# One weight slot for the compressed keys and values, and VectorE writes the shifted copy

### What is the reference?

```
proj = h @ w_in                       # (256, D_IN); kc and vc are 128 columns each: 2 groups x 64
k_cmp, v_cmp, cmp_end = compress_kv(heads(kc, 2), heads(vc, 2), cmp_pos, cmp_w1, cmp_w2)
```

### Which lines change?

The slots `("kc",)` and `("vc",)` become one, `("kvc",)`: its first 128 columns are the keys (2 groups x 64), its second 128 the values, none of them doubled. One job takes the place of two, with `ngO`, `cT` and `rope` each one place earlier in the list. VectorE writes all of `kc2` from the one bank: for keys and values and each group, the low half, and the high half shifted by a token, each 64 partitions x 256 (or 255) elements. The last token of the high half isn't written any more (no window reads it). VectorE's two remainders between `kc` and `vc` and ScalarE's two roundings go with the slot.

```diff
-    s += [("fk", i) for i in range(2)] + [("kk",), ("kc",), ("vc",)] + [("fv", i) for i in range(2)] + [("vv",)]
+    s += [("fk", i) for i in range(2)] + [("kk",), ("kvc",)] + [("fv", i) for i in range(2)] + [("vv",)]
...
-    job(("kc",), "bank_taken_dve")
-    job(("vc",), "bank_taken_dve")
+    job(("kvc",), "bank_taken_dve")
...
-            over, normed, picked = (2 * SLOT_AT[key] + NR for key in (("up", 3), ("fk", 1), ("kc",)))
+            over, normed, picked = (2 * SLOT_AT[key] + NR for key in (("up", 3), ("fk", 1), ("kvc",)))
...
-            proj_T(("kc",), ("kc",))
-            proj_T(("vc",), ("vc",))
+            proj_T(("kvc",), ("kvc",))
...
-            pieces(6)
+            pieces(4)
             act.wait_ge(S("x_rstd"), 3)
...
-            def compressed_input(j, name):
-
-
-                b = got(dve, name).rearrange("p (k t) -> p k t", k=2)
+            def compressed_input():
+
+                b = got(dve, ("kvc",)).rearrange("p (j t) -> p j t", j=2)
                 low, high = slice(0, HD), slice(HD, P)
-                tt(kc2[low, j, :, :], b[low], rows(b, low), ALU.mult)
-                tt(kc2[high, j, :, T - 1:T], b[high, :, T - 1:T], root_T[high, T - 1:T].unsqueeze(1).to_broadcast([HD, 2, 1]),
-                   ALU.mult)
-                link(tt(kc2[high, j, :, 0:T - 1], b[high, :, 1:T], root_T[high, 1:T].unsqueeze(1).to_broadcast([HD, 2, T - 1]),
-                        ALU.mult), "bank_taken_dve")
+                for j in range(2):
+                    for g, src in enumerate((low, high)):
+                        tt(kc2[low, j, g, :], b[src, j], root_T[src], ALU.mult)
+                        ins = tt(kc2[high, j, g, 0:T - 1], b[src, j, 1:T], root_T[src, 1:T], ALU.mult)
+                link(ins, "bank_taken_dve")
 
             pieces(2)
-            compressed_input(0, ("kc",))
-            pieces(2)
-            compressed_input(1, ("vc",))
+            compressed_input()
...
-        if kind in ("kc", "vc"):
-            return chunked(w2, doubled(Q_KC if kind == "kc" else Q_VC))
+        if kind == "kvc":
+            return chunked(w2, span(Q_KC))
```

More of the change, by code:

```diff
@@ L2619, in layout @@
     queries = np.concatenate([np.concatenate([span(Q_FQ + P * n, P), Q_NQ + both[P * n:P * n + P]]) for n in range(NQ)])
-    def doubled(at):
-        return np.concatenate([span(at + HD * g, HD) for g in (0, 0, 1, 1)])
     up = f["w_ffn_in"][0]
@@ L2634, in slot @@
         v = slot_rows(key)
-        return blocks(v) if key[0] in ("T1", "ck", "cq", "up", "fk", "kk", "kc", "vc") else v
+        return blocks(v) if key[0] in ("T1", "ck", "cq", "up", "fk", "kk", "kvc") else v
     def slot_rows(key):
```

### Where does the old version spend its time?

One profiled execution on the slowest core, in us unless ns is written; L12 is line 12 of the kernel. 1 busy time (PEld: TensorE's weight loads), 2 busy tenths in 40 slices (PEclk: granted clock), 3 DMA queues, 4 the chain that ended last, 5 costly groups with the idle time before them and its releaser, 6 DMA issues.

```text
span 679.1 us, 10967 instructions; the slowest of 8 cores (673.9 to 679.1 us)
## 1 busy us (share of the span) xinstructions
PE 591.8 (87%) x4260; PEld 484.5 (71%) x4260; DVE 428.3 (63%) x790; ACT 328.1 (48%) x587; POOL 38.4 (6%) x52
## 2 busy tenths in 40 slices
PE   2899999999988889999999999899999672677674
PEld 2799999998778679999999888699876331222221
DVE  3468677897676497888888744566814229643433
ACT  5587542385576585656666633556335311211112
POOL 1000000000000000000000000010000004232320
PEclk9999999999989989999999999999999967555555
DMA  8764666526344147987655565356799994999994
GB/s 254 242 172 130 184 183 168 143 64 198 108 159 145 60 122 238 290 298 260 200 182 178 182 217 187 105 180 235 238 296 329 337 320 158 329 342 337 335 344 164
DMA packets 36415, 146.20 MB, mean 215 GB/s; under 512 B 3976, under 2 KB 5256, under 8 KB 32140
## 3 DMA queue, kind: packets, MB, share of 16 engines
q1 hardware_dynamic: 28512, 103.99, 48.6%
q0 software_dynamic: 4752, 33.56, 14.6%
q10 hardware_dynamic: 3100, 7.95, 4.0%
HBM read 145.35 MB, written 1.19 MB: 216 GB/s over the span
## 4 chain that ended last, share of the span: by engine, by line
PE 65%; DMA 16%; DVE 10%; ACT 5%; issue 4%; SPq 0%; ACTq 0%; DVEq 0%; POOLq 0%
PE ring L626 11%; PE ring L630 11%; PE ring L629 11%; DMA sb_experts<-experts,sb_area 10%; PE acc L626 5%; PE acc L630 5%; PE acc L629 5%; DMA sb_whole<-wstream 3%; DMA sb_area<-mem 2%; PE acc L802 2%; PE ring L952 2%; PE ring L1351 1%; PE acc L1331 1%; PE ring L894 1%; PE acc L674 1%
## 5 line engine op out<-in xcount | busy, mean ns | idle before, releaser
L1416 ACT ACTIVATE sb_halves<-sb_raw 128x1024 fp32r<-128x1024 f32 x134 | 139.4, 1059 | 118.2 <-PE ring L626 64.3
L1921 DVE TENSOR_TENSOR sb_halves<-sb_raw,sb_halves 128x1024 fp32r<-128x1024 f32 x134 | 159.9, 1223 | 45.6 <-ACT sb_halves L1416 43.7
L626 PE MATMUL ring<-sb_XH,sb_halves 128*128 128x256 f32 x568 | 162.0, 285 | 3.8 <-DVE sb_halves L1921 3.6
L629 PE MATMUL ring<-sb_XL,sb_halves 128*128 128x256 f32 x568 | 160.8, 283 | 0.0
L630 PE MATMUL ring<-sb_XH,sb_halves 128*128 128x256 f32 x568 | 160.7, 283 | 0.0
L626 PEld LDWEIGHTS ring<-sb_XH,sb_halves 128*128 128x128 f32 x568 | 109.0, 192 | 6.5 <-issue 6.1
L629 PEld LDWEIGHTS ring<-sb_XL,sb_halves 128*128 128x128 f32 x568 | 109.0, 192 | 0.0
L630 PEld LDWEIGHTS ring<-sb_XH,sb_halves 128*128 128x128 f32 x568 | 109.0, 192 | 0.0
L1331 PE MATMUL acc<-sb_xrows,sb_row_hot 64*128 64x512 f32 x64 | 37.7, 689 | 34.1 <-DVE sb_area L2501 33.1
L2501 DVE SCALAR_TENSOR_TENSOR sb_area<-sb_experts,acc 128x1024 f32<-128x1024 f32 x28 | 34.1, 1221 | 45.8 <-DMA sb_experts<-experts,sb_area 42.9
L1331 PEld LDWEIGHTS acc<-sb_xrows,sb_row_hot 64*128 64x128 f32 x64 | 15.6, 301 | 59.9 <-DVE sb_area L2501 42.8
(11 more groups left out here) (407 smaller groups left out, 1017.7 us busy)
## 6 DMA issues: line engine op xcount, KB each, us to landing
sb_raw<-wstream SPq DMA_DIRECT2D x134, 512.0 KB, 5.0
sb_area<-wstream SPq DMA_DIRECT2D x36, 512.0 KB, 12.6
sb_whole<-wstream SPq DMA_DIRECT2D x24, 512.0 KB, 15.2
sb_area<-gains ACTq DMA_DIRECT2D x3, 512.0 KB, 7.9
sb_area<-consts SPq DMA_DIRECT2D x1, 1510.0 KB, 20.0
sb_area<-mem ACTq DMA_DIRECT2D x1, 1024.0 KB, 15.0
relvec<-relrow ACTq DMA_DIRECT2D x1, 1024.0 KB
sb_keys<-keys ACTq DMA_DIRECT2D x1, 1024.0 KB, 10.3
```

The source lines that it names most:

```text
L626: ins = mm(out, w[0], x[0], start=first, stop=False)
L629: mm(out, w[0], x[1], start=False, stop=False)
L1416: A(hi[:, r, :], raw[:, r, :], ACT.Copy).then_inc(S("hi_ready"), 1)
L1921: tt(lo[:, r, :], raw[:, r, :], hi[:, r, :].bitcast(F32), ALU.subtract).then_inc(S("lo_ready"), 1)
```

### How fast was the old version?

| what | value |
|---|---|
| time, three runs | 682.02, 680.87, 681.95 us; median 681.95 us |
| profiled execution, slowest core (2) | span 679.1 us (no other time is given for it) |
| the other cores' spans | 673.9 to 678.6 us |
| TensorE products, weight loads | busy 87%, 71% |
| VectorE, ScalarE, GpSimd | busy 63%, 48%, 6% |
| DMA | 146.20 MB, mean 215 GB/s |

### Did it help?

The edit hardly moved the run time (-0.33%).

The changed kernel takes 0.9967 of the time of the kernel before (95% interval 0.9953 to 0.9980): 2.2 us less, 1.4 to 3.2. Two more comparisons gave 0.9973 (0.9956 to 0.9990) and 0.9968 (0.9955 to 0.9981). In the runs compared, the median is 679.85 us against 681.98.

The account below looks back on a forecast made before the run. The chain was 65% TensorE, 16% transfers, 10% VectorE, with a long transfer run deciding the end. 679.1 - 4.1 = 675.0 profiled, plus 2.85 to the median: 677.9 us; own range 677.0 to 678.8, whole range 676.4 to 680.3.

Parts of the forecast that it names:

- Eight held operations: VectorE's copy of `kvc`: eight operations, each held until earlier ones are done, 0.43 us apiece, 3.44 us in all.
- Rival C: The eight copy operations cost as much as 64x512 ones, 5.6 us, giving 680.2; or overlap, 2.75 us, giving 677.2; chance 0.07.
- `fv` 3.8 us earlier: TensorE's first `fv` product, behind VectorE's copy, starts at 478.26 instead of 482.06, after 2.6 us of idling.
- No piece late: TensorE waits for no piece of `fv` or `vv`; both run as before, 3.8 us earlier.
- The fourth load 4.4 us earlier: Fourth load of the long run of transfers, issued behind the last `vv` remainder, which ends at 486.0, 4.4 us earlier.
- B: TensorE at half clock for 3.4 us behind the longer gap, losing 1.7 us in `fv`: 679.6 us; chance 0.15.
- The transfers move with their gates: The long run of transfers starts when its loads are released, 4.1 us earlier; its bytes and rate stay.
- D: The run of transfers, full from 494, does not move whatever TensorE does: 681.95 us; chance 0.06.
- E: Slower than before: the clock stays low behind the gap; 694 us if through `fv` and `vv`; chance 0.04.

Follow-up runs that it names:

- `vv` first: The changed kernel with `vv`'s slot and job put between `kvc` and `ngO`, ahead of `fv`: 0.9914 of the time of the kernel before.

### Why was the prediction right or wrong?

- **Eight held operations.** 3.44 us worked out, 3.48 measured. Starts lie 0.43 us apart, and with four operations 0.70, each behind the end of the one before. The rule of the Trainium skill (VectorE: DVE Perf Modes, section on two Vector instructions with no wait between them), that an output in another quadrant holds the instruction, agrees; no run had operations of this size that stay in one half, so what the hold costs here was not measured. Rival C is out on both sides.
- **`fv` 3.8 us earlier.** 8.05 less 4.28 is 3.77 us. Right, on every core.
- **No piece late.** Right: on core 0 `fv` and `vv` run in 16.90 us without a gap.
- **The fourth load 4.4 us earlier.** This step missed its size even where the clock was kept: 16.43 less 12.67 is 3.8. I had ScalarE round a piece in the moment in which TensorE starts the one that frees it; the signal comes with that piece's first finished product. The second trace with the filled gap has the first `fv` product at 478.72 and the rounding at 479.28, 0.56 us later. The last remainder ahead of the fourth load waits for such a rounding; the row of 489.19 in the earlier trace rows showed it already, with 0.23 us idle. So this load moves with `fv`, 3.8 us, and not with VectorE's order, 4.4 us.
- **The clock (B, at 0.15).** This is the step that failed. I argued that half of the cores had kept their clock at a gap of 2.80 us and weighed it as unlikely. 18 of 24 cores lost it, half of all for 5.6 us or more, where I had priced 3.4 us. On these `fv` and `vv` end 1.6 to 2.8 us later than on the cores that kept it, and the fourth load is only 0.9 to 2.2 us earlier than before. The time is the slowest core's, and the slowest core of the profiled execution was one of those hit; so the time lands between the forecast and the kernel before. The time that I gave to B, 679.6 us, 2.3 us below the kernel before, is about what was measured, and the whole range takes in the measured time only because it was widened for B and C: 679.85 us lies outside the forecast's own 677.0 to 678.8. That B's sum comes so close is in part luck, as half of the cores lost 2.6 to 2.8 us where it had 1.7, and others lost nothing. With the idle time filled the clock stayed on 16 of 16 cores, with idle time added to the old kernel it fell on 8 of 8. The rule of the Trainium skill that I cited for it (TensorE: Matmul & The Clock Gate, the HAM clock gate), that the gate follows how busy the engine was of late, agrees.
- **The transfers move with their gates (against D).** Right in kind: held by 1.7 us, the query piece came 1.6 us later. Their run isn't of one length: 59.2 to 61.3 us in the table, shorter for cores that are ahead of others. I had taken it as constant, so a cure on all cores gives less than the difference between cores suggests.
- **E** did not happen: the longest low stretch there was 6.8 us, and no trace shows one through `fv` and `vv`.

Of the 4.1 us forecast, 2.2 arrived. With the gap filled 3.2 and 2.7 arrive in the slowest core's time, which the intervals do not separate from the 3.8 us of the gates, nor from 2.2. The mean core tells them apart: 2.1 us below the kernel before with the change, 4.0 and 3.6 with the gap filled. So on the mean core the low clock took the 1.5 to 1.9 us that were missing; that it took as much on the slowest core is likely and not shown.

### What carries over to other kernels?

When work is taken off TensorE, look at what the next wait becomes: the removed products had been the cover of VectorE's copy, and the wait of 2.7 us that was left cost TensorE 1.6 to 2.8 us more through the clock on most cores. Put the next independent products under the copy in place of making the copy shorter (four operations took 0.7 us off the wait and still left the low clock on 7 of 8 cores; `vv` first cut the gap to 0.3 to 0.45 us, and the time fell by 5.3 to 6.9 us). And when a long run of transfers ends the chain, follow its first loads to the engine that lets them go, but measure what that is worth: a load held by 1.7 us cost about 2 us of time, while one let go 1.2 us earlier brought the query piece forward by 0.7 to 0.9 us and no time that could be measured.

### What did the runs show of the hardware?

A gap of 2.0 us in front of dense products was followed by the 1.2 GHz level on 7 of 8 cores, one of 2.7 us on 18 of 24 and, in the old kernel, one of 2.8 us on 8 of 8; cores of one execution with the same gap differ, and others are hit in the next. With 0.7 us of idling at the same place (the kernel before) none of 8 cores was, with 0.3 to 0.45 us (the five traces with `vv` first) none of 40, and with the gap filled none of 16.
